# Moving the last norm of two token tiles from VectorE to ScalarE and GpSimd

### What is the reference?

```python
h = h + moe_ffn(rms_norm(h, ffn_norm_g), ...)      # two experts per token, weighted and added
y = rms_norm(h, final_norm_g)                      # y = h * rsqrt(mean(h*h) + 1e-6) * final_norm_g
```

### Which lines change?

`SHARED = 2`: for tiles 0 and 1, VectorE takes only the reciprocal. After the root of tile 1, ScalarE copies both tiles from PSUM to `yout` with the reciprocal as its scale, and GpSimd multiplies them there by `fgrow`. The stores keep their order; those of tiles 0 and 1 wait for GpSimd. Tile 1's reciprocal moves up into `add_both(3)`, and `add_both(4)` waits until ScalarE has read tile 0 out of its banks. (The semaphores `rs2` and `rs3` become one, `rs_done`.)

```diff
@@ SyncE
             for i in range(TILES):
-                sp.wait_ge(S["fin_ready"], i + 1)
+                sp.wait_ge(S["fin_pool"] if i < SHARED else S["fin_ready"], i + 1 if i < SHARED else i + 1 - SHARED)
                 sp.dma_start(y_rows[i], yout[i][0:rows_of(i), :]).then_inc(S["y_out"], 16)
@@ ScalarE
                 act.activation(rt3[0:r, i:i + 1], ss3[0:r, i:i + 1], ACT.Sqrt, bias=eps[0:r], scale=1.0 / D).then_inc(S["rt_done"], 1)
+                if i == SHARED - 1:
+                    for j in range(SHARED):
+                        act.wait_ge(S["rs_done"], TILES + j + 1)
+                        act.activation(yout[j], psum[:, SUM_BANK[j] * 512:SUM_BANK[j] * 512 + D], ACT.Copy, scale=rstd3[:, j:j + 1]).then_inc(S["scaled"], 1)
@@ VectorE
             def final(i):
                 r = rows_of(i)
-                if i == 0:
+                if i == SHARED:
                     dve.wait_ge(S["late_in"], 96)
                 dve.wait_ge(S["rt_done"], 2 * TILES + i + 1)
-                dve.reciprocal(rstd3[0:r, i:i + 1], rt3[0:r, i:i + 1]).then_inc(S["rs3"], 1)
-                dve.wait_ge(S["rs3"], i + 1)
+                dve.reciprocal(rstd3[0:r, i:i + 1], rt3[0:r, i:i + 1]).then_inc(S["rs_done"], 1)
+                if i < SHARED:
+                    return
+                dve.wait_ge(S["rs_done"], TILES + i + 1)
                 dve.scalar_tensor_tensor(yout[i][0:r, :], psum[0:r, SUM_BANK[i] * 512:SUM_BANK[i] * 512 + D], rstd3[0:r, i:i + 1], fgrow[0:r, :], ALU.mult, ALU.mult).then_inc(S["fin_ready"], 1)
...
                 if i == 3:
+                    final(1)
                     dve.wait_ge(S["sum_done"], 4)
+                if i == TILES - 1:
+                    dve.wait_ge(S["scaled"], 1)
...
             final(0)
             for i in range(3, TILES):
                 add_both(i)
-            for i in range(1, TILES):
+            for i in range(SHARED, TILES):
                 final(i)
@@ GpSimd, at its end
+            pool.wait_ge(S["late_in"], 96)
+            for i in range(SHARED):
+                pool.wait_ge(S["scaled"], i + 1)
+                pool.tensor_tensor(yout[i], yout[i], fgrow, ALU.mult).then_inc(S["fin_pool"], 1)
```

More of the change, by code:

```diff
@@ L314, in program @@
         SUM_BANK = (6, 2, 4, 0, 6)
+        SHARED = 2
         g2cols = at(o, KD); o += KD
@@ L387, in program @@
             sums_t sums_a kt_done kt_act kt_dve sl_done smx_done sex_done srec_done spv_done son_done sot_done sot_ev knew_ev att_all
-            g_done raw_ev gs_done br_ev m_done h_done h_add rs2 x2t x2e xn2_r r_done r_add sum_done
+            g_done raw_ev gs_done br_ev m_done h_done h_add rs_done x2t x2e xn2_r r_done r_add sum_done
             gexp_in gexp_out tri_ready a_ready rank_done flag_ready zero_st zero_w dest_ready sc_st
-            y_comb sq3 rs3 fin_ready y_out part_in sidx_set oh_ready tok_done tok_out sidx_in dvc plc passed first_half over_add""").split()}
+            y_comb scaled sq3 fin_pool fin_ready y_out part_in sidx_set oh_ready tok_done tok_out sidx_in dvc plc passed first_half over_add""").split()}
         s_x = [sem(f"x_in{i}") for i in range(TILES)]
@@ L1439, in _ @@
                 act.activation(rt2[0:r, i:i + 1], ss2[0:r, i:i + 1], ACT.Sqrt, bias=eps[0:r], scale=1.0 / D).then_inc(S["rt_done"], 1)
-                act.wait_ge(S["rs2"], i + 1)
+                act.wait_ge(S["rs_done"], i + 1)
                 if i >= 2:
@@ L1735, in take_turned @@
                 dve.wait_ge(S["rt_done"], TILES + i + 1)
-                dve.reciprocal(rstd2[0:r, i:i + 1], rt2[0:r, i:i + 1]).then_inc(S["rs2"], 1)
+                dve.reciprocal(rstd2[0:r, i:i + 1], rt2[0:r, i:i + 1]).then_inc(S["rs_done"], 1)
             def take_logits(i):
                 r = rows_of(i)
-                dve.wait_ge(S["rs2"], i + 1)
+                dve.wait_ge(S["rs_done"], i + 1)
                 dve.wait_ge(S["r_done"], i + 1)
```

### What does the profiler show before the change?

The page is one execution under the profiler, slowest core; times in us unless marked ns, Lnnn a source line. Parts: engine busy times, 40 slices in busy tenths (PEclk is TensorE's granted clock), DMA queues, the critical chain, the costliest instruction groups (busy, mean ns, idle before and its releaser), DMA issues.

```text
span 1046.1 us, 13877 instructions
## 1 busy us (share of the span) xinstructions
PE 943.4 (90%) x5531; PEld 596.3 (57%) x5531; DVE 383.4 (37%) x845; ACT 176.6 (17%) x402; POOL 213.1 (20%) x307
## 2 busy tenths in 40 slices
PE   7989999999999999999998998997887887887885
PEld 6744444777777767764553665654554554554551
DVE  3169999977543322321173121111101101101117
ACT  3143111313343324001030000000000000000003
POOL 2740641062111210000002121121111111111112
PEclk9999999999999999999999999999999999999999
DMA  9930212222207647931059999999999999999996
GB/s 343 387 128 1 75 36 98 87 80 82 81 1 229 252 165 187 392 113 62 27 233 362 420 421 422 425 422 420 426 425 420 423 424 422 427 423 422 421 398 232
DMA packets 53821, 282.82 MB, mean 270 GB/s; under 512 B 8815, under 2 KB 9683, under 8 KB 33159
## 3 DMA queue, kind: packets, MB, share of 16 engines
q1 hardware_dynamic: 43095, 245.72, 58.6%
q0 software_dynamic: 10624, 36.44, 9.6%
q10 hardware_dynamic: 56, 0.01, 0.0%
HBM read 266.89 MB, written 22.65 MB: 277 GB/s over the span
## 4 chain that ended last, share of the span: by engine, by line
PE 55%; DMA 27%; DVE 3%; issue 1%; ACT 1%; SPq 1%; POOL 0%; POOLq 0%; ACTq 0%; DVEq 0%
DMA arena<-in_w_exp_up 26%; PE psum L842 6%; PE psum L1017 6%; PE psum L864 5%; PE psum L679 5%; PE psum L1035 5%; PE psum L1128 5%; PE psum L1129 5%; PE psum L1146 3%; PE psum L957 1%; PE psum L1120 1%; PE psum L910 1%; PE psum L936 1%; PE psum L1059 1%; PE psum L995 1%
## 5 line engine op out<-in xcount | busy, mean ns | idle before, releaser
L1128 PE MATMUL psum<-arena 128*64 128x256 f32 x960 | 164.2, 399 | 39.2 <-DMA arena<-in_w_exp_up 39.2
L1129 PE MATMUL psum<-arena 128*64 128x256 f32 x960 | 162.3, 394 | 0.0
L1146 PE MATMUL psum<-arena 128*64 128x512 f32 x512 | 116.9, 597 | 17.7 <-ACT arena L1456 17.7
L1128 PEld LDWEIGHTS psum<-arena 128*64 128x64 f32 x960 | 79.7, 141 | 88.2 <-DMA arena<-in_w_exp_up 46.6
L1877 DVE TENSOR_TENSOR arena<-arena,psum 128x256 f32<-128x256 f32 x32 | 13.5, 421 | 266.4 <-ACT arena L1452 266.4
L1129 PEld LDWEIGHTS psum<-arena 128*64 128x64 f32 x960 | 94.5, 143 | 15.8 <-issue 1.3
L679 PE MATMUL psum<-arena 128*128 128x512 f32 x192 | 84.5, 594 | 0.2 <-ACT arena L1329 0.2
L1146 PEld LDWEIGHTS psum<-arena 128*64 128x64 f32 x512 | 40.4, 136 | 72.1 <-issue 72.1
L1452 ACT ACTIVATE arena<-psum 128x256 f32<-128x256 f32 x32 | 12.3, 384 | 406.9 <-PE psum L1129 378.7
L2156 POOL CAST arena<-arena 128x1 int32 x30 | 5.6, 185 | 315.5 <-DVE arena L1887 315.5
L1887 DVE COPY arena<-psum 128x512 f32<-128x512 f32 x30 | 20.8, 692 | 129.2 <-PE psum L1146 129.2
(11 more groups left out here) (326 smaller groups left out, 1166.3 us busy)
## 6 DMA issues: line engine op xcount, KB each, us to landing
arena<-in_w_exp_down SPq DMA_DIRECT2D x32, 2048.0 KB, 36.8
arena<-in_w_exp_gate SPq DMA_DIRECT2D x28, 2048.0 KB, 32.5
arena<-in_w_exp_up SPq DMA_DIRECT2D x19, 2048.0 KB, 36.9
arena<-in_w_exp_up SPq DMA_DIRECT2D x26, 1024.0 KB, 31.3
arena<-in_w_in SPq DMA_DIRECT2D x7, 2048.0 KB, 9.3
y_d<-arena SPq DMA_DIRECT2D x1, 8192.0 KB
arena<-in_w_exp_gate SPq DMA_DIRECT2D x7, 1024.0 KB, 15.8
arena<-in_x_prompt SPq DMA_DIRECT2D x8, 512.0 KB, 6.3
```

The source lines that it names most:

```text
L1128: pe.matmul(bank(2 + s, 256, rows), x_k, gate, start=(k == 0), stop=(k == KD - 1), skip_group_check=True)
L1129: last = pe.matmul(bank(2 + s, 256, rows, 256), x_k, up, start=False, stop=(k == KD - 1), skip_group_check=True)
L1146: last = pe.matmul(bank(4 + s, 512, slice(at_row, at_row + 64)), hT[s][:, k % 2, CAP * (k // 2):CAP * (k // 2) + CAP], wd[j][:, k, 512 * h ...
```

### How long did it take before?

| | |
|---|---|
| Time, median of 3 runs | 1048.49 us (1047.87 to 1048.66) |
| Profiled execution | 1047.77 us, span 1046.1 us |
| Busy: TensorE / VectorE / ScalarE / GpSimd | 943.4 / 383.4 / 176.6 / 213.1 us |
| Granted TensorE clock | 0.986 |
| Chain that ended last, 995 to 1047 us, lines 1953 / 1891 / 1966 | 12.3% / 11.9% / 10.0% |
| VectorE's last instruction ends | 1042.66 us |
| Last ScalarE root (tile 4, line 1497) | 1040.28 us, 0.29 us long |
| Start of tile 4's TensorE add (line 1221) | 1037.17 us, 1.93 us long |

### What happened to the run time?

Run time stayed within half a per cent, up by 0.30%.

The changed kernel is slower: 1051.05 us median (1049.31 to 1051.96, 8 runs) against 1048.18 us (1045.72 to 1048.93, 8 runs) for the kernel before. The ratio is 1.0030, 95% interval [1.0019, 1.0041], so the loss is clear of the noise. The profiled execution took 1051.66 us, with a span of 1050.1 us.

The account below looks back on a forecast made before the run. The prediction took VectorE's chain in the last 20 us, then the last store, as the bound. Two 1.28 us passes removed, only partly regained, less up to 0.3 us for stores, save 1.3 to 1.6 us: 1047.0 us, range 1046.2 to 1048.1.

Parts of the forecast that it names:

- forecast (1041.05 - 1022.95): Tail on VectorE: tile 4's last pass was forecast to end at 1041.05; the first add began at 1022.95 in the kernel before.
- two VectorE passes of 1.28 us leave the chain: VectorE's tail after the experts: two 1.28 us passes are taken out, but only part of the 2.6 us comes back.
- tile 4's own path through TensorE and ScalarE: Tile 4's square (1.02 us), sum's read and root (0.3 us) let its reciprocal start near 1039.6, with VectorE idle before it.
- the adds of tiles 3 and 4 move up by 1.3 us: Removing tile 0's pass at 1030.74 moves both adds up about 1.3 us, less some 0.2 us for tile 1's reciprocal.
- VectorE's add passes keep 1.28 us beside GpSimd: VectorE's tail: tile 4's second add starts near 1034.8 instead of 1035.83; no lengthening of add passes beside GpSimd was counted.
- Its slower case: GpSimd's products take twice as long beside VectorE's passes; tile 1 ready near 1042.1, stores queue, about 1050.5 us; chance 0.06.
- GpSimd needs about 2.35 us for a product: Tiles 0 and 1 on GpSimd: each product takes about 2.35 us, by 2.64 us for 1152 columns.
- the products would be ready near 1035.1 and 1037.5: GpSimd's products of tiles 0 and 1 in the tail: ready near 1035.1 and 1037.5.
- ScalarE's two scaled copies cost nothing: Two copies of about 1.02 us each from 1031.7 delay tile 2's square, which VectorE needs only near 1036.
- the stores might pile up for 0.3 us: Tiles 1 and 2 are stored together and may keep the queue busy up to tile 4, which can cost 0.3 us.
- behind VectorE's last pass only the last store counts: Kernel's end: VectorE's last pass ends at 1042.66 in the kernel before, and the last store lands about 3.0 us later.

### Why was the prediction wrong?

The forecast was 1047.0 us, 0.14% faster, in a range of 1046.2 to 1048.1; the kernel took 1051.05 us, 0.30% slower (0.19% to 0.41%).

**Main cause.** GpSimd's two products with the norm weights read two operands from SBUF while VectorE adds the last tiles, and the add passes read two operands from SBUF as well; the two engines take turns instead of running side by side. Two add passes of tiles 3 and 4 took 2.84 and 2.91 us instead of 1.28, that is 1.56 + 1.63 = 3.19 us, and both lie on the chain that sets the end. With the products alone left out, both passes took 1.28 us and the kernel took 1048.19 us, ratio to before 1.0001 [0.9991, 1.0011]. With GpSimd filling the same tiles at the same moments for about as long, but reading nothing, the passes stayed at 1.28 us and the kernel took 1047.71 us. With the products moved behind the adds, every add pass took 1.28 us, and so did the last passes beside the products, which have one operand in PSUM and one in SBUF.

The Trainium skill, "SBUF — State Buffer", section "Who interferes with whom", states that a VectorE instruction with two SBUF inputs contends with a GpSimd instruction that reads SBUF and not with one that only writes it, that one with at most one SBUF input does not contend outside the modes that use both port pairs, and that the port pair the two engines share is an exclusive lock. The runs agree: 2.84 and 2.91 us beside reads, 1.28 us beside fills, and 1.28 us with one SBUF input.

**Second cause: the gain that remained had a wait under it.** The rows of tile 3 are gathered by indirect DMA. The kernel before came to that add 9.06 us after its first add (1022.95 to 1032.01) and did not wait. Without tile 0's last pass VectorE was there about 1.2 us sooner, but could start only 10.03 us after the first add (1023.31 to 1033.34), having idled 2.15 us. So the rows also came at least 0.97 us later than in the trace of the kernel before; why is not shown. With the products left out it idled 2.29 us for gathers in all. With two earlier gathers left out as well it did not idle and the kernel took 1045.48 us, ratio 0.9976 [0.9966, 0.9986].

**A third limit: GpSimd's own end.** In the three kernels in which GpSimd worked in the last 20 us on the two tiles, its closing DRAIN ended 8.9 us after its last instruction: at 1049.5 after 1040.60 in the changed kernel, at 1050.6 after 1041.67 with the products behind the adds, at 1045.2 after 1036.28 with fills only. With the products behind the adds this alone set the end: VectorE was done at 1042.54, sooner than before, and the kernel took 1052.43 us. In the changed kernel it was 0.3 us short of setting it, because the turns had pushed the second product back as well. By estimate from these rows, products ready at 1037.5, as forecast, give a program end near 1046.6 (8.9 us for the DRAIN, 0.2 us from there to the end of the span), where the kernel before ended at 1046.1: even without the taking of turns the forecast gain would not have come. That is worked out from the traces and not shown by a run.

The stretch from VectorE's first add to the end of its last pass holds the account of the first two. The first column is from one trace of each kernel, and the sum takes the run without products and with two gathers fewer as its base, the only one in which VectorE met neither obstacle. The TensorE clock's 1.07 us is told in the last section.

| kernel | stretch, us | sum, us |
|---|---|---|
| before | 19.71 | |
| forecast (1041.05 - 1022.95) | 18.10 | |
| without products, two gathers fewer | 17.75 | base |
| changed | 23.34 | 17.75 + 2.15 gathers + 3.19 turns = 23.09 |
| without products | 21.31 | 17.75 + 2.29 gathers + 1.07 TensorE clock = 21.11 |
| GpSimd only writes | 20.06 | 17.75 + 1.15 gathers + 1.07 TensorE clock = 19.97 |
| products after the adds | 19.40 | 17.75 + 1.44 gathers = 19.19 |

Point by point:

- That two VectorE passes of 1.28 us leave the chain, and that tile 4's own path through TensorE and ScalarE limits what comes back: right. The forecast's 18.10 us for this stretch was nearly what the undisturbed run showed, 17.75 us.
- That the adds of tiles 3 and 4 move up by 1.3 us: wrong. This step took it for granted that tile 3's rows would be there, only because no wait stood in the trace of the kernel before; that shows that they came no later than 1032.01, not that they came earlier.
- That VectorE's add passes keep 1.28 us beside GpSimd: wrong, and the step that turned a gain into a loss. The forecast asked only whether VectorE could slow GpSimd, and not whether GpSimd could hold VectorE. Its slower case, products twice as long and the stores queueing behind tile 1, had a chance of 6% for a loss over 0.2% and came to 1050.5 us; that this is near 1051.05 is luck, for the products took 1.99 and 3.00 us and no store queued. The kernel before showed the conflict: a GpSimd subtraction at 2.62 us beside a VectorE scan with two SBUF operands, and about 1.1 us without it.
- That GpSimd needs about 2.35 us for a product: a little too long, 1.99 us, and of no consequence.
- That the products would be ready near 1035.1 and 1037.5: right for the first (1035.10), 3.1 us off for the second (1040.60). Its scaled copy had to wait for a reciprocal that stood behind tile 3's late and long add.
- That ScalarE's two scaled copies cost nothing: right. They took 1.09 and 1.11 us, and no pass on the chain waited for them.
- That the stores might pile up for 0.3 us: they did not. They landed in 2.6 us (median of the four large ones) and 3.0 us, as before.
- That behind VectorE's last pass only the last store counts: incomplete. The sum put nothing for GpSimd's closing DRAIN, which ends 8.9 us after its last product.

### What carries over to other kernels?

Before work is moved from VectorE to GpSimd, count the SBUF operands of what VectorE does at that moment: with two on VectorE and a GpSimd instruction that reads SBUF, the engines take turns, and a product that is off the chain by its data lands on it by its reads (3.19 us here for 2.6 us of passes taken off). Put such work beside passes that have one operand in PSUM, or where VectorE is idle. And near a program's end look at when GpSimd's closing DRAIN ends: with the products moved to the very end, it was the last thing the program waited for. And a pass taken out ahead of a DMA wait saves only as much as the data are early; a row without a wait does not tell how early they are.

### What did the runs show of the hardware that was not expected?

- A blocked instruction is recorded as busy, on both engines: GpSimd's second product shows 3.00 us, of which 1.99 is the product and the rest VectorE's pass before it; VectorE's passes show 2.84 and 2.91 us of "busy" time. VectorE's busy total rose by only 0.4 us (383.4 to 383.8), for two passes had gone.
- TensorE's granted clock fell in the tail of three of the six kernels. In the changed kernel, after 4.46 us without work, it fell to 0.51 (1038 to 1040 us), the 1.2 GHz level: the matmuls for tile 3 took 3.39 us instead of 1.98, off the chain. Without the products, after 2.17 us of idleness, it fell to 0.50, and that was on the chain: tile 4's square started 3.10 us after the last add instead of 2.03, which is the 1.07 us. With fills only, after 1.90 us, it fell to 0.50 as well, and the same stretch was 3.09 us. In the kernel before, after 2.00 us of idleness, the clock stayed at 1.00, so the length of the last pause does not tell by itself.
- The gathers do not arrive at a fixed time: tile 3's add could start 8.86, 9.26, 10.03 and 10.11 us after the first add in the four traces in which VectorE waited for them.
- GpSimd's closing DRAIN ended 8.9 us after its last instruction, a product or a fill, in all three kernels that gave it such work in the tail. With the products behind the adds it ended at 1050.6, 3.7 us after SyncE was through, and set the end of the program.
